# The closing layer norm of a mixture-of-experts step: five row tiles loaded early, nine tiles scaled and shifted by TensorE

## Chip, cores, metric

One core of one Trainium2 chip runs the kernel. The metric is the device time of one execution in microseconds; lower is better. The engines are TensorE (PE, its weight loads PEld), VectorE (DVE), ScalarE (ACT), GpSimd (POOL) and SyncE (SP, which here issues most DMAs).

## What is computed

One layer of a hybrid decoder on 2,048 prompt tokens and 8 sample tokens of 1,024 channels, all in fp32. A combined input projection feeds a gated chunk mixer and a state-space mixer; their outputs go through one projection, a residual and a layer norm. Then 16 experts in four groups, two experts a token, and the last layer norm, which is the part that changes:

```python
x = layer_norm(DEEPNORM_ALPHA * x + mix, ln1_g, ln1_b)
x = layer_norm(DEEPNORM_ALPHA * x + grouped_moe(x, w_router, router_bias, w_gate, w_up, w_down), ln2_g, ln2_b)

def layer_norm(x, g, b):
    mu = x.mean(-1, keepdims=True)
    var = jnp.square(x - mu).mean(-1, keepdims=True)
    return (x - mu) * lax.rsqrt(var + LN_EPS) * g + b
```

## The kernel before

The expert stage walks 48 tiles of 128 gathered rows (`NT`), sorted by expert; lists that aren't full and whole tiles at the end are padding. For each tile GpSimd gathers rows from `x1_dram` (`gather`), TensorE turns them, multiplies by the gate and up weights and by the down weights, ScalarE and VectorE evict the product into `yo` (`result`), and GpSimd adds it to the rows of `acc_dram` by an indirect DMA (`add`, semaphores `added`). `acc_dram` already holds the residual.

The last layer norm works on 17 tiles (`ORDER`: the 8 sample rows, then 16 tiles of 128 prompt rows), which SP loads from `acc_dram` into `zi`. `zi` lies over weight buffers (`wgu` slot 1 and `raw`), and `g2_row` and `b2_row` (the scale and shift vectors, broadcast to all partitions) lie over the gather buffer, so SP first waits until the last tile has been turned (`x_turned`, `prep_done`). Each engine runs its own list in the order of the code and waits on semaphores:

- VectorE: for a tile of kind N the statistics (`bn_stats`, `bn_aggr`, variance, L2326 to L2330), for other kinds only the variance from ScalarE's sum of squares (L2322); then `centre`, one pair of tiles later: (row - mean) x scale in one instruction (L2337, L2339), with the scale vector read from PSUM.
- ScalarE: for the kinds S and U the mean and the sum of squares (`act_stats`, L2456 to L2460), and for N and S the product with 1/std (`scale`, L2471).
- GpSimd: the power -0.5 of two variances (L2178), and for N and S the sum with the shift vector (`shift`, L2170). For kind U VectorE does product and sum itself (L2345).
- SP: a store for each finished tile, in order.

The kinds are `KINDS = "NNNNNNNNNNNSUSUSU"`, a letter a tile. TensorE has no work here.

## Time and profile before

| | |
|---|---|
| runs | 1325.23, 1327.16, 1327.24 us; median 1327.16 us |
| profiled execution, first to last instruction | 1326.7 us |
| busy in it | PE 1197.5, DVE 929.0, ACT 526.3, POOL 479.1 us |
| granted TensorE clock, mean | 0.956 of full |
| last expert product ends | about 1270.5 us from the start |
| last shift ends | 1320.6 us |

The profile is of one execution; its span is what the steps below are measured against. The busy shares are means over stages with different limits: TensorE is busy for 90% of the span and not at all in the last 56 us, in which the layer norm runs.

### The profile page before, as it was taken

The page shows a single profiled execution, that of the slowest core. Times are in us where ns is not written, and L with a number is a line of the kernel's source. Part 1 is how long each engine was busy: PE and PEld are TensorE (multiplying, and loading weights), DVE is VectorE, ACT ScalarE, POOL GpSimd, SP SyncE. Part 2 cuts the span into 40 slices and gives each one's busy share as a digit, 9 for nine tenths or more (in the row PEclk, how much of TensorE's full clock was granted, in tenths as well). Part 3 has the DMA queues.
Part 4 walks back from the last instruction along what each step waited for, and adds up shares of the span by engine and source line. Part 5 has one row for each costly group of instructions (what it writes and reads, how often), then busy time and mean ns, then how long its engine had stood idle before and what let it go on. Part 6 is the DMA issues. An engine that isn't in the chain of part 4 may idle for free. (4 is left out here: it accounts for less than half of the span.)

```text
span 1326.7 us, 24018 instructions
## 1 busy us (share of the span) xinstructions
PE 1197.5 (90%) x7133; PEld 1021.8 (77%) x7134; DVE 929.0 (70%) x2023; ACT 526.3 (40%) x847; POOL 479.1 (36%) x552
## 2 busy tenths in 40 slices
PE   7999999999878889999998778999999999999920
PEld 7997999878767656888787677888887888888820
DVE  3463997468866655568877577777777777777776
ACT  4131110111003353232332125666666666666564
POOL 4008860110030004323222032545454554546457
PEclk9999999999989999999989788999999999999975
DMA  9599684576255332577877665899999789755495
GB/s 255 179 318 281 213 255 120 143 263 223 81 142 153 92 134 71 173 263 252 271 281 264 230 254 206 276 270 288 309 284 302 235 235 314 211 126 102 101 361 214
DMA packets 142834, 290.05 MB, mean 219 GB/s; under 512 B 54632, under 2 KB 71608, under 8 KB 131472
## 3 DMA queue, kind: packets, MB, share of 16 engines
q1 hardware_dynamic: 126320, 231.99, 50.7%
q0 software_dynamic: 15408, 55.12, 17.7%
q10 hardware_dynamic: 1040, 2.10, 0.5%
q8 instruction: 38, 0.62, 0.2%
q14 instruction: 28, 0.23, 0.1%
HBM read 177.90 MB, written 111.13 MB: 218 GB/s over the span
## 5 line engine op out<-in xcount | busy, mean ns | idle before, releaser
L2267 DVE TENSOR_TENSOR wgu<-w_raw,wgu (+1 forms) x192 | 229.7, 1219 | 85.1 <-ACT wgu L2378 83.6
L2532 PE MATMUL p_gu<-wgu,xg_high 128*128 x768 | 246.4, 402 | 8.3 <-DVE xg_low L2260 4.5
L2378 ACT CAST wgu<-w_raw x188 | 192.7, 1052 | 57.1 <-issue 54.0
L2532 PEld LDWEIGHTS p_gu<-wgu,xg_high 128*128 128x128 f32 x768 | 141.6, 191 | 42.3 <-issue 15.1
L2532 PE MATMUL p_gu<-wgu,xg_low 128*128 x384 | 151.7, 395 | 0.0
L2141 POOL TENSOR_TENSOR spare_e<-nothing 128x1 f32<-128x1 f32 x48 | 46.5, 968 | 219.6 <-DVE yo L2286 219.6
L2142 POOL DMA_INDIRECT acc_rows<-yo,si x48 | 112.3, 2340 | 8.7 <-issue 8.7
L1899 PE MATMUL p_out<-w_out_high,mixt_high 128*128 128x512 f32 x256 | 103.5, 404 | 0.0
L1899 PE MATMUL p_out<-w_out_high,mixt_low 128*128 128x512 f32 x256 | 101.6, 397 | 0.0
L1899 PE MATMUL p_out<-w_out_low,mixt_high 128*128 128x512 f32 x256 | 101.5, 396 | 0.0
L2532 PEld LDWEIGHTS p_gu<-wgu,xg_low 128*128 128x128 f32 x384 | 72.9, 190 | 15.8
L2556 PE MATMUL p_d<-wd_high,ht_high 128*128 x192 | 80.2, 418 | 1.3 <-DVE ht_low L2280 1.3
L701 PE MATMUL pxs<-xt_high,w_xs_high 128*128 128x256 f32 x256 | 75.6, 295 | 2.7 <-DVE xt_low L482 2.0
L419 ACT ACTIVATE ya<-pu 128x256 f32<-128x256 f32 x32 | 12.2, 383 | 163.8 <-PE pu L701 163.8
L2556 PE MATMUL p_d<-wd_high,ht_low 128*128 x192 | 75.9, 395 | 0.0
L2556 PE MATMUL p_d<-wd_low,ht_high 128*128 x192 | 75.7, 394 | 0.0
L2260 DVE TENSOR_TENSOR xg_low<-p_xt,xg_high 128x512 fp32r<-128x512 f32 x96 | 61.7, 684 | 16.9 <-ACT xg_high L2365 14.8
L701 PE MATMUL pxs<-xt_high,w_xs_low 128*128 128x256 f32 x256 | 73.2, 286 | 0.0
L701 PE MATMUL pxs<-xt_low,w_xs_high 128*128 128x256 f32 x256 | 73.2, 286 | 0.0
L701 PE MATMUL pu<-xt_high,w_u_high 128*128 128x256 f32 x256 | 72.5, 283 | 0.0
L701 PE MATMUL pu<-xt_low,w_u_high 128*128 128x256 f32 x256 | 72.5, 283 | 0.0
L701 PE MATMUL pu<-xt_high,w_u_low 128*128 128x256 f32 x256 | 72.4, 283 | 0.0
(478 smaller groups left out, 2946.4 us busy)
## 6 DMA issues: line engine op xcount, KB each, us to landing
w_raw<-in_w_gate SPq DMA_DIRECT2D x16, 1024.0 KB
w_raw<-in_w_up SPq DMA_DIRECT2D x16, 1024.0 KB
wd_high<-w_down_high SPq DMA_DIRECT2D x16, 1024.0 KB
wd_low<-w_down_low SPq DMA_DIRECT2D x16, 1024.0 KB
ya_u<-in_w_down SPq DMA_DIRECT2D x46, 256.0 KB, 4.1
w_down_low<-ya_r SPq DMA_DIRECT2D x46, 256.0 KB, 6.7
acc_rows<-ax SPq DMA_DIRECT2D x18, 512.0 KB, 8.0
w_down_high<-yb_r SPq DMA_DIRECT2D x34, 256.0 KB, 7.0
```

The source lines that it names most:

```text
L419: nc.scalar.activation(ya[:, 2 * i:2 * i + 2, f, :], pu[f % 2][:, 0:XH].rearrange("p (t n) -> p t n", n=P), ACT.Gelu_apprx_tanh).then_inc( ...
L701: mm = t.matmul(banks[f % 2][:, 0:XH], (w_hi, w_lo)[h][w][:, k, f * P:(f + 1) * P], xt[x][:, i % 2, k, :], start=(k == 0 and x + h == 0), ...
L1899: mm = t.matmul(po[b][m][0:n, :], mixt[x][:, b, k, 0:n], wo[w][:, k, m * SUP:(m + 1) * SUP], start=(k == 0 and x + w == 0), stop=(k == KD ...
L2141: gp.tensor_tensor(spare[:], nothing[:], nothing[:], ALU.add)
L2142: gp.indirect_dma_start(acc_dram, bass.IndirectOffsetOnAxis(ap=si[:, b:b + 1], axis=0), yo[:, b, :], None, compute_op=ALU.add).then_inc(ad ...
L2260: low = tt(xl[:, b, part, :], pt_x[h], xh[:, b, part, :].bitcast(F32), ALU.subtract)
L2267: low = tt(wgu[:, slot, 1, at], raw[:, slot, at], wgu[:, slot, 0, at].bitcast(F32), ALU.subtract)
L2378: nc.scalar.copy(wgu[:, slot, 0, at], raw[:, slot, at]).then_inc(hi_set, 1)
L2532: mm = t.matmul(pg[b][:, :, :], x[:, b, k, :], w[h][:, k], start=(k == 0 and x is xh and h == 0), stop=(k == KD - 1 and x is xl))
L2556: mm = t.matmul(pd[m][:, :], ht[x][:, b, k, :], w[h][:, k, m * SUP:(m + 1) * SUP], start=(k == 0 and x + h == 0), stop=(k == 1 and x == 1))
```

## The change

Five tiles (the sample rows and prompt tiles 0 to 3) are loaded as soon as the last scatter-add that belongs to real rows has landed, the four prompt tiles to a buffer of their own, `zi_early`. The other twelve are loaded after the scale and shift vectors, as the tail of the expert stage permits. The kinds are now `"NPNQNQNQNQNQNQNQP"`. For N (eight tiles) ScalarE scales and GpSimd shifts as before. For P and Q (nine tiles) GpSimd makes a diagonal matrix of the 1/std values (`spread`), TensorE adds in PSUM the shift vector (ones in two rows times the shift vector, split in a rounded part and the rest, `b_parts`) and the diagonal times the centred row, and ScalarE copies the two halves out (`lift`). VectorE makes the statistics for N and P, ScalarE for Q. Each tile is centred with its own pair, directly after the statistics. The accumulators are `pd` and `pg` in turn.

```diff
+            EARLY = 4
+            zi_early = sb("zi_early", [P, EARLY, D], where=Place(nc, early_at))
+            rows = Place(nc, zi_at)
+            b_high, b_parts = (sb(n, [2, D], F32R, where=rows) for n in ("b_high", "b_parts"))
+            diag = sb("diag", [P, 2, P], where=rows)
...
-            KINDS = "NNNNNNNNNNNSUSUSU"
+            KINDS = "NPNQNQNQNQNQNQNQP"
...
+            def lift_rows(m):
+                return [x[:, :] for x in pd] if m % 2 else [x.rearrange("p m f -> p (m f)") for x in pg]
...
                 sp.wait_ge(te_set, 3)
                 real = [sp.value_load(tab_r[0:1, n:n + 1], min_val=16, max_val=NT * 8) for n in range(2)]
                 for n in range(2):
                     sp.wait_ge(added[n], real[n])
-                for c in (ORDER[n] for n in ARRIVE):
-                    n = tokens(c)
-                    sp.dma_start(zi[0:n, c, :], acc_dram[c * P:c * P + n, :]).then_inc(acc_in[c], 16)
+                rows_in([c for c in ORDER if c < EARLY or c == CH])
+                sp.wait_ge(prep_done, NT)
+                sp.wait_ge(x_turned, NT)
+                for dst, name in ((g2_row, "ln2_g"), (b_both, "ln2_b"), (b2_row, "ln2_b")):
+                    sp.dma_start(dst[:], bass.AP(tensor=a[name].tensor, offset=0, ap=[[0, dst.shape[0]], [1, D]])).then_inc(row2_in, 16)
+                rows_in([c for c in ORDER if EARLY <= c < CH])
...
+                def spread(n):
+                    m = lifts(n)
+                    if m > 2:
+                        gp.wait_ge(lift_prod, m - 2)
+                    gp.tensor_tensor(diag[:, m % 2, :], ident[:], rstd2[:, n:n + 1].broadcast_to([P, P]), ALU.mult).then_inc(diag_set, 1)
...
+                    for m in range(n, n + w):
+                        if m in LIFTED:
+                            spread(m)
+                    for m in range(n - 2, n):
+                        if m >= 0 and m not in LIFTED:
+                            shift(m)
...
+                dve.wait_ge(b_split, 1)
+                stt(b_parts[:], b_high[:].bitcast(F32), less[:, 0:1], b_both[:], ALU.mult, ALU.add).then_inc(b_split, 1)
                 result(NT - 1, 1, False)
...
-                result(NT - 1, 1, False)
                 act.wait_ge(xt_lo, NT)
-                act.wait_ge(row2_in, 32)
+                act.wait_ge(row2_in, 48)
+                nc.scalar.copy(b_high[:], b_both[:]).then_inc(b_split, 1)
                 for h in range(2):
                     nc.scalar.copy(pt_x[h].rearrange("p k n -> p (k n)"), g2_row[:, h * SUP:(h + 1) * SUP]).then_inc(g_set, 1)
-                act.wait_ge(h_set, NT)
-                for h in range(2):
-                    nc.scalar.copy(pg[h].rearrange("p m f -> p (m f)"), b2_row[:, h * SUP:(h + 1) * SUP]).then_inc(g_set, 1)
+                result(NT - 1, 1, False)
...
+                def lift(n):
+                    m, row = lifts(n), row_of(ORDER[n])
+                    act.wait_ge(lift_prod, m)
+                    for h, part in enumerate(lift_rows(m)):
+                        nc.scalar.copy(row[:, h * SUP:(h + 1) * SUP], part).then_inc(lifted, 1)
...
+                for n, cs in PAIRED:
+                    for m in range(n, n + len(cs)):
+                        if m not in LIFTED:
+                            scale(m)
+                    for m in range(n - 2, n):
+                        if m in LIFTED:
+                            lift(m)
                     for m in AHEAD[n // 2 + 2:n // 2 + 3]:
                         act_stats(m)
...
+                for m, n in enumerate(LIFTED, 1):
+                    if m > 2:
+                        pe.wait_ge(lifted, 2 * (m - 2))
+                    for h, part in enumerate(lift_rows(m)):
+                        t.matmul(part, ones2[0:2, :], b_parts[:, h * SUP:(h + 1) * SUP], start=True, stop=False)
+                    pe.wait_ge(diag_set, m)
+                    pe.wait_ge(centred, n + 1)
+                    for h, part in enumerate(lift_rows(m)):
+                        mm = t.matmul(part, diag[:, m % 2, :], row_of(ORDER[n])[:, h * SUP:(h + 1) * SUP], start=False, stop=True)
+                    mm.then_inc(lift_prod, 1)
```

Left out of the diff: `ones2` moves to a place that lives until the end, and one more GpSimd constant (`less`, 0 and -1 on two partitions) is made in the stage before.

GpSimd's list in the layer norm before, from its first root on (`rstd` is the root, `zi<-zi,b_row` the shift):

```order
L2178 TENSOR_TENSOR rstd_8271<-var_8270,half_8276 128x2 x2
L2170 TENSOR_TENSOR zi<-zi,b_row 8x1024
L2170 TENSOR_TENSOR zi<-zi,b_row 128x1024
L2178 TENSOR_TENSOR rstd_8271<-var_8270,half_8276 128x2
L2170 TENSOR_TENSOR zi<-zi,b_row 128x1024 x2
L2178 TENSOR_TENSOR rstd_8271<-var_8270,half_8276 128x2
L2170 TENSOR_TENSOR zi<-zi,b_row 128x1024 x2
```

The same place in the changed kernel (`diag` is the new diagonal):

```order
L2207 TENSOR_TENSOR rstd_8273<-var_8272,half_8278 128x2
L2199 TENSOR_TENSOR diag<-ident,rstd_8273 128x128
L2207 TENSOR_TENSOR rstd_8273<-var_8272,half_8278 128x2
L2199 TENSOR_TENSOR diag<-ident,rstd_8273 128x128
L2193 TENSOR_TENSOR zi<-zi,b_row 8x1024
L2207 TENSOR_TENSOR rstd_8273<-var_8272,half_8278 128x2
L2199 TENSOR_TENSOR diag<-ident,rstd_8273 128x128
L2193 TENSOR_TENSOR zi_early<-zi_early,b_row 128x1024
```

A pair of tiles had one root and two shifts on GpSimd; it now has a root, a diagonal and one shift.

SP's list before, from the last weight load on (`tab_r` holds the counts of real tiles, ISA rows read them into registers):

```order
L2100 DMA g_row<-in_ln_g 128x1024
L2100 DMA b_row<-in_ln_b 128x1024
L2102 TENSOR_LOAD tab_r
L2102 ISA x2
L2102 TENSOR_LOAD tab_r
L2102 ISA x2
L2107 DMA zi<-acc_rows 8x1024
L2107 DMA zi<-acc_rows 128x1024 x16
```

The same place in the changed kernel:

```order
L2121 TENSOR_LOAD tab_r
L2121 ISA x2
L2121 TENSOR_LOAD tab_r
L2121 ISA x2
L2118 DMA zi<-acc_rows 8x1024
L2118 DMA zi_early<-acc_rows 128x1024 x4
L2128 DMA g_row<-in_ln_g 128x1024
L2128 DMA b_both<-in_ln_b 2x1024
L2128 DMA b_row<-in_ln_b 128x1024
L2118 DMA zi<-acc_rows 128x1024 x12
```

The register loads and five of the 17 tile loads moved ahead of the two vectors and of the wait for the end of the expert stage; twelve tile loads stay behind them.

TensorE's list ends before with the last expert product; in the changed kernel these rows follow it (`ones` and `b_parts` the shift vector, `diag` the scaled identity, `p_d` and `p_gu` the accumulators):

```order
L2624 MATMUL p_d<-b_parts,ones_6088 128x512 x2
L2628 MATMUL p_d<-zi_early,diag 128x512 x2
L2624 MATMUL p_gu<-b_parts,ones_6088 128x512 x2
L2628 MATMUL p_gu<-zi_early,diag 128x512 x2
L2624 MATMUL p_d<-b_parts,ones_6088 128x512 x2
L2628 MATMUL p_d<-zi,diag 128x512 x2
```

Nine such groups of four products stand there, on two sets of accumulators in turn.

## Rows read from the trace of the kernel before

**Rows 1.** Busy time by stretch: us, busy us of each engine (instructions), clock, DMA share, GB/s.

```profile
1276.00:1278.00 2.00, 0.00 (x0) 0.00 (x0) 1.92 (x7) 1.94 (x4) 0.23 (x1) 0.50 1.08 336
...
1300.00:1310.00 10.00, 0.00 (x0) 0.00 (x0) 7.02 (x11) 6.17 (x9) 10.00 (x7) 0.50 0.47 193
```

**Rows 2.** The chain that ended last, from 1298: start, us, what.

```profile
1298.32 4.68 POOL zi L2170 x2
...
1318.24 2.35 POOL zi L2170
```

**Rows 3.** Timeline of ScalarE and VectorE: start, us, instruction, idle before.

```profile
1270.51 0.58 ACT L2421 COPY yo<-p_d 128x512 f32<-128x512 f32 x1 [3.76 <-PE p_d L2556]
1270.51 0.69 DVE L2286 COPY yo<-p_d 128x512 f32<-128x512 f32 x1 [3.30 <-PE p_d L2556]
...
1273.07 1.05 ACT L2456 ACTIVATE junk<-zi 128x1024 f32<-128x1024 f32 x1
...
1275.75 1.06 ACT L2456 ACTIVATE junk<-zi 128x1024 f32<-128x1024 f32 x1
...
1291.45 2.32 ACT L2471 ACTIVATE zi<-zi,rstd 128x1024 f32<-128x1024 f32 x2 [0.77 <-DVE zi L2337]
```

**Rows 4.** Timeline of VectorE from 1294: start, us, instruction.

```profile
1294.08 1.28 DVE L2326 BATCH_NORM_STATS2 st<-zi 128x6 f32<-128x512 f32 x2
...
1295.71 2.46 DVE L2337 SCALAR_TENSOR_TENSOR zi<-zi,ag,p_xt 128x1024 f32<-128x1024 f32 x2
...
1298.09 1.28 DVE L2326 BATCH_NORM_STATS2 st<-zi 128x6 f32<-128x512 f32 x2
```

**Rows 5.** Groups by line in the layer norm: busy, mean ns, idle before.

```profile
L2178 POOL TENSOR_TENSOR rstd<-var,half 128x2 f32<-128x2 f32 x8 | 5.6, 698 | 3.4 <-DVE var L2330 3.4
...
L2322 DVE TENSOR_SCALAR var<-ssq 128x1 f32<-128x1 f32 x6 | 0.7, 146 | 0.0
```

**Rows 6.** Groups by line on GpSimd, whole kernel.

```profile
L376 POOL TENSOR_TENSOR tq<-c_ni,p_im 128x256 f32 x14 | 9.6, 684 | 0.0
...
L2151 POOL TENSOR_TENSOR tilehot<-hot,gate_k 128x384 f32<-128x384 f32 x1 | 3.0, 3007 | 0.0
```

**Rows 7.** Timeline of TensorE: start, us, instruction.

```profile
487.98 1.02 PE L1435 MATMUL p_y<-yb,k_lag 128*128 128x512 f32 x2
488.84 0.60 PE L1459 MATMUL p_turn<-ident,h 128*8 128x128 f32 x4
...
804.34 0.40 PE L2532 MATMUL p_gu<-wgu,xg_low 128*128 x1
804.57 1.03 PE L2532 MATMUL p_gu<-wgu,xg_high 128*128 x2
805.40 0.63 PE L2532 MATMUL p_gu<-wgu,xg_low 128*128 x1
```

**Rows 8.** SP's waits and issues; a wait of VectorE; scatter-adds and their landing.

```profile
SPq L2098 <- PE p_xt L2517: 92.0, 1, 92.0
...
1255.22 0.47 SPq L2100 DMA_DIRECT2D b_row<-in_ln_b  x1
...
1258.19 19.50 SPq L2107 DMA_DIRECT2D zi<-acc_rows  x17
...
1282.79 1.29 DVE L2326 BATCH_NORM_STATS2 st<-zi 128x6 f32<-128x512 f32 x2 [1.10 <-DMA zi<-acc_rows]
...
L2142 POOL DMA_INDIRECT acc_rows<-yo,si x48: 1562/2400/2444, 828.8 to 1272.0; - x48
...
DMA to landing us min/median/max: 5.7/11.8/20.3
```

**Rows 9.** Busy time by stretch, TensorE busy (first column after us) and its clock.

```profile
460.00:464.00 4.00, 2.28 (x19) 1.41 (x15) 0.09 (x1) 2.63 (x5) 0.00 (x0) 1.00 0.00 0
...
804.00:808.00 4.00, 4.00 (x12) 3.11 (x12) 3.52 (x4) 3.98 (x5) 0.49 (x2) 0.57 1.01 413
...
808.00:810.00 2.00, 2.00 (x10) 1.68 (x9) 1.11 (x1) 0.34 (x1) 0.00 (x0) 1.00 0.97 395
```

More of the change, by code:

```diff
@@ L1510, in hybrid_step @@
         padrow, ones_e = sb("padrow", [P, NT], where=steady), sb("ones_e", [P, E], where=steady)
-        below, ones2 = (sb(n, [P, P], F32R, where=steady) for n in ("below", "ones2"))
+        below = sb("below", [P, P], F32R, where=steady)
+        late_ones = Place(nc, base - P * 4 - 32)
+        ones2, less = sb("ones2", [P, P], F32R, where=late_ones), sb("less", [2, 1], where=late_ones)
+        assert late_ones.at <= base
         reset = sb("reset", [P, E, TILES], where=steady)
@@ L2029, in hybrid_step, with shifts, lifts @@
             ORDER = [CH, *range(CH)]
-            KINDS = "NNNNNNNNNNNSUSUSU"
-            AHEAD = [n for n in range(TILES) if KINDS[n] != "N"]
-            ARRIVE = [0, 1]
-            for n in range(2, TILES):
-                if KINDS[n] == "N":
-                    ARRIVE += [*AHEAD[len(ARRIVE) // 2 - 1:len(ARRIVE) // 2], n]
-            ARRIVE = list(dict.fromkeys(ARRIVE + AHEAD))
-            assert sorted(ARRIVE) == list(range(TILES)) and len(KINDS) == TILES
-            def finished(n):
-                of = "U" if KINDS[n] == "U" else "NS"
-                return sum(k in of for k in KINDS[:n + 1])
+            KINDS = "NPNQNQNQNQNQNQNQP"
+            LIFTED = [n for n in range(TILES) if KINDS[n] in "PQ"]
+            AHEAD = [n for n in range(TILES) if KINDS[n] in "SQ"]
+            assert len(KINDS) == TILES
+            def shifts(n):
+                return sum(k in "NS" for k in KINDS[:n + 1])
+            def lifts(n):
+                return sum(k in "PQ" for k in KINDS[:n + 1])
             def by_act(n):
-                return sum(k != "N" for k in KINDS[:n + 1])
+                return sum(k in "SQ" for k in KINDS[:n + 1])
+            def lift_rows(m):
+                return [x[:, :] for x in pd] if m % 2 else [x.rearrange("p m f -> p (m f)") for x in pg]
             PAIRED = [(n, ORDER[n:n + 2]) for n in range(0, TILES, 2)]
@@ L2095, in _, with rows_in @@
                     down_landed(e)
-                sp.wait_ge(prep_done, NT)
-                sp.wait_ge(x_turned, NT)
-                for dst, name in ((g2_row, "ln2_g"), (b2_row, "ln2_b")):
-                    sp.dma_start(dst[:], bass.AP(tensor=a[name].tensor, offset=0, ap=[[0, P], [1, D]])).then_inc(row2_in, 16)
+                def rows_in(cs):
+                    for c in cs:
+                        n = tokens(c)
+                        sp.dma_start(row_of(c), acc_dram[c * P:c * P + n, :]).then_inc(acc_in[c], 16)
                 sp.wait_ge(te_set, 3)
@@ L2164, in _, with shift @@
                     add(NT - GS + b, b % 2, False)
-                def shift(n, c):
-                    if KINDS[n] == "U":
-                        return
-                    r = tokens(c)
-                    gp.wait_ge(scaled, finished(n))
-                    gp.tensor_tensor(zi[0:r, c, :], zi[0:r, c, :], b2_row[0:r, :], ALU.add).then_inc(shifted, 1)
+                def shift(n):
+                    r, row = tokens(ORDER[n]), row_of(ORDER[n])
+                    gp.wait_ge(scaled, shifts(n))
+                    gp.tensor_tensor(row, row, b2_row[0:r, :], ALU.add).then_inc(shifted, 1)
+                def spread(n):
[3 more added lines that the diff above has]
+                    gp.tensor_tensor(diag[:, m % 2, :], ident[:], rstd2[:, n:n + 1].broadcast_to([P, P]), ALU.mult).then_inc(diag_set, 1)
                 gp.memset(half2[:], -0.5).then_inc(half_set, 1)
                 gp.wait_ge(half_set, 1)
-                gp.wait_ge(row2_in, 32)
-                for n, cs in PAIRED:
+                gp.wait_ge(row2_in, 48)
+                for i, (n, cs) in enumerate(PAIRED):
                     w = len(cs)
@@ L2178, in _ @@
                     gp.tensor_tensor(rstd2[:, n:n + w], var2[:, n:n + w], half2[:, 0:w], ALU.pow).then_inc(rstd_set, 1)
[L2179 to L2181 removed]
+                    gp.wait_ge(rstd_set, i + 1)
+                    for m in range(n, n + w):
[4 more added lines that the diff above has]
+                            shift(m)
                 n, cs = PAIRED[-1]
[L2183 to L2184 removed]
+                for m in range(n, n + len(cs)):
+                    if m not in LIFTED:
+                        shift(m)
                 for n in range(2):
```

102 lines of the change are left out of this document (51 added, 51 removed).

## The prediction, made before the run

> **What bounds the kernel now.** I read the stretches first, then the chain, then the single rows. The table of stretches [rows 1] is to show which engine is full in the closing normalisation: at 1276 to 1278 VectorE 1.92 and ScalarE 1.94 of 2 us, GpSimd 0.23; at 1300 to 1310 GpSimd 10.00 of 10 against VectorE 7.02 and ScalarE 6.17, with the DMA share at 0.47. TensorE has no work in either. The chain that ended last [rows 2] says the same by name: from 1298.3 to the end it is GpSimd's shifts, two at a time in 4.68 us (2.34 each), with a root between. The last shift starts at 1318.24 and takes 2.35, so the arithmetic is over at 1320.6; 6.1 us of store and closing follow to the end of the span at 1326.7. So the stretch that counts begins when the last expert tile is evicted and ends with GpSimd; a second limit may lie just behind it, since VectorE and ScalarE are the full ones early in it.
>
> That stretch starts at 1271.2 for VectorE and 1271.1 for ScalarE: both evict the last product at 1270.51, after idle times of 3.30 and 3.76 us [rows 3].
>
> **Prices in the old order.** VectorE [rows 4]: from a tile's statistics at 1294.08 to the centring at 1295.71 are 1.63 us; two centrings, 1295.71 to 1298.09, take 2.38, so 1.19 each. A variance from ScalarE's squares is 0.15 [rows 5]. ScalarE [rows 3]: one set of statistics every 2.68 us (1273.07 to 1275.75), two scalings in 2.32 (1.16 each), an eviction of 512 columns 0.58. GpSimd: 0.70 a root [rows 5], 2.34 a shift.
>
> **The change part by part.** (1) Six of 14 shifts leave GpSimd: 6 x 2.34 = 14.0 us. (2) The three tiles that VectorE finished itself stop doing so: 6 halves at some 0.6 each (half a centring), 3.6 us; it also has one tile less of statistics (10, not 11). (3) ScalarE scales 8 tiles, not 14, but evicts 9 lifted tiles (two copies, 1.16 each) and does statistics for 7 tiles, not 6. Two copies of the shift row into PSUM (1.2 us by that eviction) go. (4) Centring follows the statistics of its own pair; it needs only the mean, so nothing new waits.
>
> New engine totals from 1271. VectorE: 10 x 1.63 + 7 x 0.15 + 17 x 1.19 = 16.3 + 1.0 + 20.2 = 37.5, thus to 1308.7 without a gap. ScalarE: 7 x 2.68 + 8 x 1.16 + 9 x 1.16 = 38.5, to 1309.6; its statistics run two tiles ahead, and the last set, behind five scalings and four lifts, is done near 1300.3, while VectorE asks for it at 1303.3: 3 us of slack. GpSimd: 8 x 2.34 + 9 x 0.70 plus nine new diagonals. A pair takes VectorE 1.63 + 0.15 + 2.38 = 4.16; GpSimd 0.70 + 2.34 + one diagonal.
>
> The diagonal (128x128, one operand broadcast) is not in the trace. The rows around it are the 128x256 product at 0.68, by elements 0.34, and the broadcast product of 128x384, 3.01 whole or by elements 1.0 [rows 6]; the first is my lower bound, 3.01 the upper. I take 0.4, since size and plain layout are nearest to the 0.68 row. GpSimd's pair is then 3.44, inside 4.16. At 1.0 it is 4.04, still inside, and adds 0.6 at the end.
>
> TensorE, idle before, now gets 2 x 512 columns of a two-row product and 2 x 512 columns of a full fp32 product for each of 9 tiles. At the full level a 512-column product in the rounded fp32 form starts 0.23 after the one before (804.34 to 804.57); at the lower, 0.415 (two from 804.57 to 805.40). The gate products of the state-space part are full fp32, 512 columns, and their two records take 0.86 at the full level (487.98 to 488.84) [rows 7]. A lift is 2 x 0.23 + 2 x 0.86 = 2.2 us at 2.4 GHz; at 1.2 GHz I price fp32 as four of the 0.415, so 2 x 0.415 + 2 x 1.66 = 4.15.
>
> The row for fp32 is 3.7 times the rounded form. The Trainium skill's page Perfetto Trace Analysis, section Engine Utilization, halves TensorE's rate for FP32_LOW_HIGH; read as the rule for this form it gives 0.47 a product, and the end 0.8 us earlier. The row is this kernel's own, so the sum keeps 0.86.
>
> (5) Loads. SP reached its long wait (92.0 us, for the last turn of an expert tile) about 1162; now it first waits for the last real scatter-add, then loads five tiles to places of their own. Scatter-adds start 828.8 to 1272.0, 47 steps of 9.43 [rows 8]. 2,056 tokens with two experts each are 4,112 rows, 32.1 lists of 128, plus on average half a list for each of 16 experts: about 40 of the 48. The fortieth is added near 1197; with the median 11.8 us of landing that leaves some 46 us before the two rows are due at 1255. The five tiles are there when VectorE starts. Of the rest, twelve tiles come behind the two rows, and the two register loads that lay between the issue of the shift row (1255.22, 0.47 long) and 1258.19 are gone: 2 us sooner. Pace: VectorE waited 1.10 us until 1282.79 for the tenth tile of the old order, that is two rows of half a megabyte each and nine tiles as large in 28 us from 1255, 2.6 us apiece. The two rows land by 1260.5, the first of the twelve near 1263, wanted at 1273.8; the last near 1291, wanted at 1305.8. Arrival stops mattering, which by the 1.10 us was little.
>
> (6) The split of the shift row (a copy of 1024 elements on ScalarE, at most its 1.05 [rows 3], and a product on VectorE, 1.2 like a centring) and the two copies of the scale row (1.16) now come ahead of the last eviction. I cost them at nothing: they fit in the idle 3.76 and 3.30 us, which begin at 1266.7, six microseconds after the rows land. Were they late, VectorE's, ScalarE's and TensorE's starts would move one for one. The iota and the moved constants lie in an earlier stage; a fraction of a microsecond, taken as nothing.
>
> **The sum.** VectorE's last centring ends at 1308.7. Behind it come one fp32 pair 1.72, two copies 1.16 and about 0.2 of handing over: 1311.8 if TensorE is at 2.4 GHz and on time. It won't be for all of it. The clock is at 0.50 from 1276 to 1278 [rows 1], when the first lift is due (1277). It came back under unbroken work (804 to 808: 4.00 us busy, 0.57 as the mean; 808 to 810: 1.00), and it held 1.00 with 2.28 of 4 us busy at 460 to 464 [rows 9]. Lifts at the full level fill 2.2 of 4.16, which resembles the second row. Near the end, TensorE waits for accumulators that ScalarE frees, a longer hole, so some of the last three lifts probably run low. Of the bounds 0 and 4.4 (the first rival) I take 1.7: 1313.5. With 6.1 behind it the span is 1319.6 against 1326.7, a gain of 7.1. The profiled span is 0.46 below the median of the runs, 1327.16; the same gap carried over gives **1320.1**.
>
> **Rivals.** *TensorE low throughout.* Nine lifts of 4.15 from 1277 (the first without its two-row product) end at 1313.5 at best, near 1315 with the waits for accumulators; 1316.2 with the copies, 1322.3 with the tail: **1322.8**. For it: the clock is low when the lifts begin. Against: 4.15 of 4.16 us is unbroken work, and under that it rose. The Trainium skill, TensorE: Matmul & The Clock Gate, section HAM oscillation — how this bites in real kernels, tells of a kernel whose bursts between waits each began on the lower clock; by that rule this rival would be the case. The trace has rows for either side.
>
> *GpSimd stays the bound (slower).* If the diagonal costs like the whole broadcast row, 3.01, a pair on GpSimd is 0.70 + 3.01 + 2.34 = 6.05; eight pairs from the first root at 1274.6, the first without a shift, reach 1320.7; the lone last tile adds root and diagonal (0.55 + 3.01), product and copies (3.1): 1327.4, with the tail 1333.5: **1334**. Nine diagonals lie in that chain, so from about 2.25 us each the change loses. Against: that row wrote into an interleaved table and had three times the elements.
>
> *The early load isn't early.* If the last real tile were the 47th, its scatter-add (1262.6 by the pace) would land at 1274.4 and SP, which takes its queue in order, would issue the two rows 19 us late, so that they land at 1280, and the split, the scale copies and the last eviction behind them begin the stretch some 12 us late: **1332**. Up to the 45th it costs nothing. Against: 40 lists are expected.
>
> *DMA.* Three stores close together at the end instead of two could add the 1.3 us that half a megabyte takes at the 413 GB/s of 804 to 808 [rows 9]; it is inside the range, not a case.
>
> **Chances.** Forecast case (VectorE's program sets the end, 1318.7 to 1321.5) 0.64; TensorE low 0.20; GpSimd bound 0.06; early load late 0.03; the rest, spread over both sides, 0.07. A change of 0.2% is 2.7 us here, about what a measurement can tell. Faster takes the first two and a little of the rest: 0.86; within 0.2% 0.07; slower 0.07. Eight in ten: from 1317.0 (all lifts at 2.4 GHz, 1318.4, less run-to-run 1.4) to 1324.3 (low throughout and 1.5 more).
>
> **What would show it.** Right: VectorE without idle from 1271 to about 1309; GpSimd's pairs around 3.4 us with waits for VectorE; loads of five tiles before 1254; fp32 lift products of 0.86 or 1.66 a piece; the chain's last steps TensorE, ScalarE, a store. Wrong: GpSimd still in the chain after 1300, ScalarE waiting over 3 us for lifts early on, any wait of VectorE for a tile, or TensorE's lift beyond 4.8 us, from where nine in a row from 1277 eat the whole gain.

## The result, and the profile after

The changed kernel takes 1317.1 us (median of 4 runs, 1314.67 to 1319.07) where the kernel before, on the same chip, takes 1326.4 (4 runs, 1325.23 to 1327.24): ratio 0.9926, 95% interval 0.9909 to 0.9943, 9.3 us by the medians. The forecast was 1320.1. The direction was right, and so was the source of the gain; the gain was forecast some 2 us too small, and the path by which the kernel ends was taken wrongly.

The profiled execution took 1316.68 us, its span (first to last instruction) 1314.9. First the table of busy time by stretch (us, busy us of TensorE, its weight loads, VectorE, ScalarE, GpSimd with instruction counts, granted clock, DMA share, GB/s), which answers to [rows 1]:

```profile
1270.00:1280.00 10.00, 5.22 (x8) 1.97 (x8) 9.77 (x21) 9.71 (x19) 6.18 (x7) 0.66 1.05 309
1280.00:1290.00 10.00, 7.13 (x18) 2.61 (x16) 9.77 (x23) 9.81 (x18) 8.06 (x10) 1.00 0.77 315
1290.00:1300.00 10.00, 6.73 (x14) 2.15 (x12) 9.85 (x19) 9.81 (x18) 8.68 (x7) 0.82 0.56 229
1300.00:1310.00 10.00, 8.76 (x17) 3.12 (x16) 5.92 (x13) 5.33 (x9) 7.13 (x7) 0.84 0.72 289
```

VectorE and ScalarE are now the full engines up to 1300, GpSimd is not full anywhere, and TensorE's granted clock, as the mean of a stretch, is 0.66, 1.00, 0.82 and 0.84: it moves between its two levels. The chain of instructions that ended last, which was GpSimd's shifts in [rows 2], now ends so (start, us, what):

```profile
1298.36 0.60 ACT zi L2498
...
1299.00 1.22 PE p_d L2624 x2
1300.22 3.38 PE p_d L2628 x4
...
1306.84 1.93 PE p_d L2628 x4
...
1308.80 0.59 ACT zi L2498
```

No shift is left in it. From 1299 to 1308.8 TensorE runs without a gap (L2624 the shift row, L2628 diagonal times row), one pair of products took 3.38 us, VectorE's last centring was over at 1306.07, and TensorE came to it at 1306.84.

But this chain holds only the engines' instructions, and the span ends with the stores. GpSimd's last three instructions, SP's last three stores (tiles 14 and 15 together, then 16), and the busy tenths of the DMA engines, 0.2 us a digit from 1307 on:

```profile
1304.96 0.56 POOL L2207 TENSOR_TENSOR rstd<-var,half 128x1 f32<-128x1 f32 x1 [0.50 <-DVE var L2367]
1305.60 0.40 POOL L2199 TENSOR_TENSOR diag<-ident,rstd 128x128 f32<-128x128 f32 x1
1305.96 2.35 POOL L2193 TENSOR_TENSOR zi<-zi,b_row 128x1024 f32<-128x1024 f32 x1
```

```profile
1308.34 0.81 SPq L2138 DMA_DIRECT2D out_y_prompt<-zi  x2
1309.90 0.33 SPq L2138 DMA_DIRECT2D out_y_prompt<-zi  x1
```

```profile
DMA  9898500000399999989999999999991000000000
```

SP stores in the order of the tiles. Tile 15's copies were over at 1307.30, but its store stands behind that of tile 14, which waits for GpSimd's last shift, over at 1308.31. The three stores then keep the DMA engines full from 1309.2 to 1313.0, and the last one, for which the last lift and its copies (over at 1309.87) were needed, comes in its turn. GpSimd's groups by line (busy, mean ns, idle before and its releaser), against [rows 5, 6]:

```profile
L2193 POOL TENSOR_TENSOR zi<-zi,b_row 128x1024 f32<-128x1024 f32 x5 | 11.8, 2365 | 0.0
L2207 POOL TENSOR_TENSOR rstd<-var,half 128x2 f32<-128x2 f32 x8 | 5.6, 700 | 7.0 <-DVE var L2359 6.1 <-DVE var L2367 0.9
L2199 POOL TENSOR_TENSOR diag<-ident,rstd 128x128 f32<-128x128 f32 x9 | 3.6, 401 | 0.7
```

The diagonal, which no row of before showed, takes 0.40 us, and GpSimd now waits 7.0 us for VectorE's variances ahead of its eight paired roots. TensorE's timeline, against [rows 7]:

```profile
1274.89 3.75 PE L2628 MATMUL p_d<-zi_early,diag 128*128 128x512 f32 x4 [4.78 <-DVE zi_early L2376]
...
1283.04 1.95 PE L2628 MATMUL p_d<-zi,diag 128*128 128x512 f32 x4 [0.86 <-DVE zi L2374]
...
1300.15 3.46 PE L2628 MATMUL p_d<-zi,diag 128*128 128x512 f32 x4
...
1306.78 1.98 PE L2628 MATMUL p_d<-zi,diag 128*128 128x512 f32 x4
```

Four records are the two products of a lift: 1.95 to 1.98 at the full level, 3.75 at the lower.

Time can now be split at three points: VectorE's first statistics, the end of its last centring, the end of the last arithmetic. I call the first part VectorE's list, the first two together the stretch, and what follows to the end of the span the rest. The column "all" is stretch and rest, and "from shift" counts from the end of GpSimd's last shift to the end of the span. The table holds every profile of this study; a ratio is that of the runs to the runs of before on the same chip.

| kernel | start | list | behind it | stretch | rest | all | from shift | median us | ratio (95%) |
|---|---|---|---|---|---|---|---|---|---|
| before | 1271.12 | | | 49.5 | 6.1 | 55.6 | 6.1 | 1326.4 | |
| before again (e11) | 1266.74 | | | 49.9 | 6.1 | 56.0 | 6.1 | 1325.92 | 0.9994 (0.9983 to 1.0005) |
| changed | 1269.08 | 37.0 | 3.8 | 40.8 | 5.0 | 45.8 | 6.6 | 1317.1 | 0.9926 (0.9909 to 0.9943) |
| changed again (e5) | 1272.11 | 37.0 | 3.2 | 40.2 | 5.7 | 45.9 | 6.7 | 1317.8 | 0.9917 (0.9894 to 0.9940) |
| e1 rows late | 1269.67 | 37.0 | 4.2 | 41.2 | 5.8 | 47.0 | 6.7 | 1317.69 | 0.9942 (0.9927 to 0.9958) |
| e2 idle products | 1273.86 | 37.9 | 9.6 | 47.6 | 4.0 | 51.5 | 8.6 | 1325.3 | 1.0002 (0.9977 to 1.0026) |
| e3 no lifts | 1272.28 | 37.0 | 15.9 | 52.9 | 6.1 | 59.0 | 6.1 | 1331.05 | 1.0038 (1.0022 to 1.0054) |
| e4 diagonals twice | 1265.55 | 37.0 | 3.4 | 40.4 | 5.7 | 46.2 | 6.6 | 1318.57 | 0.9957 (0.9944 to 0.9970) |
| e6 last in halves | 1271.55 | 37.1 | 4.4 | 41.5 | 4.4 | 46.0 | 6.7 | 1318.78 | 0.9930 (0.9906 to 0.9953) |
| e7 short lifts | 1268.51 | 37.0 | 2.5 | 39.4 | 6.4 | 45.9 | 6.7 | 1317.52 | 0.9926 (0.9901 to 0.9951) |
| e8 last by GpSimd | 1270.80 | 37.0 | 4.2 | 41.2 | 6.1 | 47.3 | 6.1 | 1318.74 | 0.9935 (0.9917 to 0.9953) |
| e9 moved | 1266.31 | 35.6 | 3.9 | 39.5 | 5.9 | 45.4 | 6.7 | 1315.84 | 0.9931 (0.9917 to 0.9944) |
| e10 one shift more | 1268.19 | 37.1 | 6.4 | 43.5 | 4.1 | 47.6 | 6.7 | 1318.66 | 0.9950 (0.9933 to 0.9966) |
| e12 products ahead | 1270.47 | 37.1 | 4.4 | 41.5 | 6.1 | 47.6 | 6.6 | 1318.55 | 0.9931 (0.9910 to 0.9951) |
| e13 hole closed | 1271.15 | 37.1 | 5.3 | 42.4 | 5.2 | 47.7 | 6.7 | 1317.85 | 0.9922 (0.9903 to 0.9941) |
| e14 full rows | 1269.10 | 37.1 | 4.2 | 41.3 | 6.4 | 47.7 | 6.7 | 1317.71 | 0.9939 (0.9920 to 0.9958) |

An interval is some 2 us wide to each side, so the ratios part only e2, e3 and the kernel before from the others, and e4 by a hair from some of them. Below that, the parts of the span are the measure, one profile each. The list is 37.0 or 37.1 in all kernels that leave it as it is (37.9 in e2).

The last column is the steadiest. In the eleven profiles in which ScalarE's last copies end 0.2 to 2.6 us behind GpSimd's last shift, the span ends 6.6 to 6.7 us behind that shift, wherever the copies lie. Only in e2, where they end 4.7 us behind it, it is 8.6. So the changed kernel's end hangs on GpSimd's last shift and the stores behind it, and "stretch" by itself does not measure a gain.

### The profile page after: what moved, and what is told of

It is laid out like the page before. It is cut to its first block and busy times, and to the rows that moved or that the text cites. A ratio compares the mean times of both kernels' runs of the same rounds, so it can differ in the third digit from the quotient of the medians.

```text
span 1314.9 us, 24146 instructions
## 1 busy us (share of the span) xinstructions
PE 1223.9 (93%) x7187; PEld 1030.1 (78%) x7188; DVE 922.9 (70%) x2014; ACT 531.6 (40%) x863; POOL 470.5 (36%) x556
```

## The experiments

**Which engine's relief gave the gain.** The theory: the shifts taken off GpSimd. The rivals: the early loads, or GpSimd still at the end. e1 issues all row loads late:

```diff
-                rows_in([c for c in ORDER if c < EARLY or c == CH])
...
-                rows_in([c for c in ORDER if EARLY <= c < CH])
+                rows_in(ORDER)
```

> The changed kernel, with all 17 tile loads issued after the small rows, as before the change, and none early; the places of the tiles and everything else stay. By the theory that the gain comes from the shifts taken off GpSimd: the same time within 0.5 us (1317.1, ratio to the changed kernel 1.000), since 17 loads from 1253.9 us land by about 1272 in the order in which they are used, a tile is used each 2.2 us from 1269 on, and VectorE waits for no tile. By the rival that the early loads carry a part of the gain: 1.1 to 3 us slower (1318.2 to 1320), with a wait of VectorE or ScalarE for a load of zi.

Measured: stretch 41.2, time 1317.69. VectorE waited for no tile. ScalarE did, twice, 2.1 us in all (its waits: engine, line, releaser, us, times, longest):

```profile
ACT junk L2479 <- DMA zi<-acc_rows: 2.1, 2, 1.5
```

The wait did not vanish: ScalarE's scalings came late, GpSimd's shifts waited 3.4 us for them in three places (nowhere in the changed kernel), and the last shift ended 3.4 us behind the list, not 2.2. From start to the end of the span are 47.0 us against 45.8 and 45.9. So by the profiles the early loads carry 1.2 us of the 10, as the rival had it, through ScalarE and GpSimd and not through VectorE; the ratios (2 us apart) don't part the two kernels.

e3 takes the lifts out and leaves the rest of the change:

```diff
-            KINDS = "NPNQNQNQNQNQNQNQP"
+            KINDS = "NNNSNSNSNSNSNSNSN"
```

> The changed kernel with no tile finished by TensorE: the nine lifted tiles are scaled by ScalarE and shifted by GpSimd like the others (17 shifts on GpSimd), their sums stay where they were (7 by ScalarE, 10 by VectorE); early loads, the centring in the same pair and the places of the tiles stay. By the theory that the shifts on GpSimd set the end: 17 shifts of 2.37 us and 9 roots of 0.68 are 46.4 us from the first root at about 1273, so the last shift ends at about 1319.5, and with 5 to 6 us behind it the time is 1325 to 1326, 8 to 9 us slower than the changed kernel and level with the kernel before. By the rival that the early loads, the earlier centring and VectorE's shorter list give the gain: 1317 to 1319.

Measured: 1331.05, above the kernel before, and a stretch of 52.9. The stretches of e3 (columns as above):

```profile
1290.00:1300.00 10.00, 0.00 (x0) 0.00 (x0) 9.77 (x24) 9.61 (x16) 9.84 (x7) 0.50 0.43 175
...
1310.00:1320.00 10.00, 0.00 (x0) 0.00 (x0) 0.00 (x0) 3.33 (x3) 9.84 (x6) 0.50 0.52 211
```

VectorE's list is 37.0 as in the changed kernel and over by 1309.26; GpSimd is full to 1325.18. So VectorE's shorter list, the early loads and the earlier centring give nothing by themselves: without the lifts the same list ends 15.9 us before the arithmetic does. My figure was 5 us too low. Some 3.3 us of it are a wait ahead of GpSimd's second root, behind which the first shift stands: that shift began 8.3 us into the stretch, and from there 17 shifts and 7 roots took the 44.6 us that their prices give. Another 1.6 are the time of an execution outside its span (1332.9 against 1331.3), of which my figure held half a microsecond at most.

e4 asks how near GpSimd is to its limit (each diagonal is made once more, to a place that nobody reads):

```diff
+                    gp.tensor_tensor(diag[:, m + 1, :], ident[:], rstd2[:, n:n + 1].broadcast_to([P, P]), ALU.mult)
                     gp.tensor_tensor(diag[:, m % 2, :], ident[:], rstd2[:, n:n + 1].broadcast_to([P, P]), ALU.mult).then_inc(diag_set, 1)
```

> The changed kernel, with each diagonal made twice on GpSimd (nine more instructions of 0.40 us, 3.6 us in all; the extra one goes to a place that nobody reads). By the theory that GpSimd no longer sets the end (it waited 7.5 us in all for VectorE's variances): the same within 0.5 us. By the rival that GpSimd still sets the end: 3.6 us slower (1320.7). Between them, if only the diagonal's lateness within a pair counts: 0.4 us slower.

Measured: list 37.0, stretch 40.4. GpSimd's idle time ahead of its paired roots fell from 7.0 to 4.6 us:

```profile
L2208 POOL TENSOR_TENSOR rstd<-var,half 128x2 f32<-128x2 f32 x8 | 5.6, 698 | 4.6 <-DVE var L2360 3.7 <-DVE var L2368 0.9
```

The waits took most of the 3.6 us up, so GpSimd's list as a whole does not set the end. Its last shift does: behind the last root one diagonal more moved it from 2.2 to 2.6 us behind the list, and the end of the span from 45.8 and 45.9 to 46.2. That is the middle one of my three cases. The median is 0.9 us above that of e1 on the same chip, and the ratio's interval lies above that of the changed kernel; the profile shows 0.3 of it, and a microsecond stays unexplained.

**Start and stretch between executions.** e5 and e11 repeat the two kernels.

> The changed kernel once more, with nothing altered. The stretch is counted here from VectorE's first statistics to the end of the last arithmetic: 49.5 us in the kernel before, 40.8 in the changed one. By the theory that the last normalisation starts 2.0 us earlier only by the spread between executions (1265.6 to 1273.9 us in the profiles of kernels with the same work ahead of it), the start lies anywhere in 1265 to 1274, the stretch is again 40.8 within 0.5, and the time is 1315 to 1319. By the rival that the change itself brings an earlier start, it lies at 1269 within 0.5.

> The kernel before, unaltered, for a second profile. If the start of the last normalisation moves by the spread alone, it lies in 1265 to 1274 again and the stretch from it to the last shift's end is 49.5 within 0.5, with 6.1 behind it. If the stretch itself moves by a microsecond or more between executions, the 8.7 us read from two profiles is no measure of the change.

Measured: the changed kernel started at 1272.11 (1269.08 before), the kernel before at 1266.74 (1271.12). So the 2.0 us earlier start in the first pair of profiles is spread; over all profiles it goes from 1265.55 to 1273.86. The stretch holds: 49.5 and 49.9 before, 40.8 and 40.2 after, and from start to the end of the span 55.6 and 56.0 against 45.8 and 45.9, a gain of 10. The chain of e5:

```profile
1307.77 0.15 DVE var L2367
1307.92 1.20 DVEq L119
1309.12 0.14 issue
1309.25 1.97 PE p_d L2628 x4
...
1311.24 0.59 ACT zi L2498
```

Here TensorE was free when the last centring ended, and the last lift began 0.14 behind it: 3.2 us to the end of the copies, where the first profile had 3.8. The span did not end sooner for it: the rest was 5.7 and not 5.0.

**TensorE's part.** e2 gives TensorE more work, so that it doesn't idle:

```diff
+                fill(24)
                 for m, n in enumerate(LIFTED, 1):
...
                     mm.then_inc(lift_prod, 1)
+                    fill(8 if m < len(LIFTED) else 0)
```

(`fill(k)` issues k products of `ones2[0:2]` by 256 columns of `b_parts`.)

> The changed kernel, with extra products of 2 rows x 256 columns into a PSUM tile that nobody reads any more: 24 ahead of the first lift and 8 behind each but the last, so that TensorE is not idle between lifts. All lifts should then show 1.95 us for their four records in place of 3.75 and 3.46 for two of them. By the theory that the lower clock holds the end only where TensorE runs back to back behind the last tiles: 0.7 us faster (VectorE's last centring ends at 1306.07, and the last lift's large products begin at once and not at 1306.84), 1316.4. By the rival that the lower clock costs its whole allowance: 1.7 us or more faster (1315.4 or below). By the rival that the clock is hidden: the same within 0.3. If the extra products get in the lifts' way: slower by up to 1 us.

Measured: 1325.3, all of the gain lost. The stretches of e2:

```profile
1280.00:1290.00 10.00, 10.00 (x19) 4.28 (x18) 9.77 (x23) 8.49 (x15) 7.41 (x7) 0.50 0.93 326
1290.00:1300.00 10.00, 10.00 (x25) 6.00 (x26) 9.84 (x19) 8.06 (x14) 6.88 (x7) 0.50 0.49 199
1300.00:1310.00 10.00, 10.00 (x34) 4.79 (x33) 8.99 (x18) 8.28 (x15) 6.22 (x7) 0.89 0.44 183
```

The clock fell in a pause ahead of the first lift and then stood at 0.50 for two whole stretches in which TensorE was busy all the time. At that level eight small products take 1.9 us from start to start and a lift 4.7, 6.6 against the 4.1 of VectorE's pair: TensorE became the bound, the case that the prediction held as its first rival, made worse by my own products. My last case had the direction, but 1 us at most. The runs scatter as no other kernel's do, and by the clock: of twelve the fastest took 1316.88 us at a mean granted clock of 0.968, the slowest 1334.55 at 0.956. So the loss goes with the clock and not with the extra products as such: in the profile the same mixture ran at 1.00 from 1304 on, and small products and lift then took 3.5 us, less than VectorE's pair.

e7 goes the other way and cuts the large products to a quarter of their columns:

```diff
-                        mm = t.matmul(part, diag[:, m % 2, :], row_of(ORDER[n])[:, h * SUP:(h + 1) * SUP], start=False, stop=True)
+                        mm = t.matmul(part[:, 0:P], diag[:, m % 2, :], row_of(ORDER[n])[:, h * SUP:h * SUP + P], start=False, stop=True)
```

> The changed kernel with the lift's large products cut to the first 128 of each 512 columns (three quarters of the scaled row are left out of the nine lifted tiles; the shift rows and the copies stay whole). A lift then takes about 0.5 us at the full level in place of 1.95, and 1 in place of 3.75 at the lower one. By the theory that VectorE's list sets the end and TensorE only adds the last lift and what it is late (0.7 us): the stretch falls by 1.5 to 2.2 us (40.8 to 38.6 to 39.3), 1.5 to 2.2 us faster. By the rival that TensorE is the bound over the whole stretch (its lifts with the lower clock): 4 us or more faster. By the rival that ScalarE's list holds the end: 0 to 0.5 us.

(Three quarters of the scaled row are left out of the lifted tiles.) Measured: stretch 39.4, that is 0.8 to 1.4 below the changed kernel, with the list at 37.0. A stretch of it:

```profile
1290.00:1300.00 10.00, 5.38 (x15) 3.26 (x15) 9.80 (x21) 9.81 (x18) 8.54 (x7) 0.50 0.57 236
```

With short bursts the clock stayed at 0.50 from 1274 to the end, and still the last lift took only 1.21 us. So TensorE's whole part in the stretch is the last lift and some tenths of lateness; it is no bound of it. And it has no part in the time: from start to the end of the span e7 takes 45.9 us like the changed kernel (45.8 and 45.9), 6.7 of them behind GpSimd's last shift, and its ratio is the same.

e6 works the last tile in halves, so that centring, lift, copy and store overlap (of its edit the centring):

```diff
+                        for h in range(2):
+                            at = slice(h * SUP, (h + 1) * SUP)
+                            stt(row[:, at], row[:, at], by, g[:, at], op, ALU.mult).then_inc(centred, 1)
```

> The changed kernel with the last tile worked in two halves of 512 columns: VectorE centres the one, then the other, TensorE lifts the first as soon as it is centred, ScalarE copies each as it is done, and each half is stored by itself. If the end is the chain centring, lift, copy, store of the last tile: the stretch falls by 0.5 (TensorE at the lower level and back to back behind the tiles before) to 1.5 us (TensorE free), from 40.8 to 39.3 to 40.3, and the rest behind it by up to 0.7 us, since the last store is half as long: 1 to 2 us faster, 1315 to 1316. By the rival that TensorE's products of the tiles ahead hold the end: the stretch falls by 0.5 at most.

Measured: 4.4 behind the list, no gain in the stretch. As its rival had it, TensorE was late: the lift before ran at the lower level (3.75 us) until 1309.6, VectorE had been done at 1308.67. From start to the end of the span it took the same 46.0. e10 keeps the halves and takes a lift away there (`KINDS` ends in "NSNQP" in place of "NQNQP").

> The halves of e6, and the lift of tile 13 given back to GpSimd (eight lifts, nine shifts; ScalarE scales it in place of copying it out). By the theory that in e6 TensorE, back to back behind the tiles ahead, took the halves' gain: with a lift less there the last two products begin as soon as VectorE has centred a half, 2.0 to 2.9 us stand behind the last centring in place of 4.4, and the stretch is 38.9 to 39.8. GpSimd's last shift (tile 14) comes 1.95 us later less its waits of 0.5 in a pair, by 1309 to 1310 on the clock of the changed kernel's profile, and does not set the end. By the rival that GpSimd is near its limit: its last shift ends last, the stretch is 41 or more.

Measured: worse, 6.4 us behind the list. TensorE's timeline of e10:

```profile
1302.50 3.75 PE L2644 MATMUL p_d<-zi,diag 128*128 128x512 f32 x4 [3.50 <-DVE zi L2384]
...
1307.33 3.78 PE L2644 MATMUL p_gu<-zi,diag 128*128 128x512 f32 x4
```

With less to do TensorE waited 3.50 us, and both last lifts came at the lower level. Was it the pause? (Tiles are numbered by their place in the order; the next three keep e10's edit.) e12 puts 16 of e2's products behind the lift of tile 11, e13 puts 30 directly ahead of the lift of tile 15 (`fill(30 if n == 15 else 0)` behind the two-row products), e14 has 16 identity products (128 rows) in the place of the 30.

> The kernel of e10 (halves, eight lifts) with sixteen of e2's small products in the one hole ahead of its last two lifts, where TensorE waited 3.50 us for VectorE and came out of it at the lower clock (3.75, 1.22 and 3.78 us for the last two lifts, which then held the end, stretch 43.5). At e2's price of 0.14 us each they take 2.3 us, so about 1.2 us of the hole is left. By the theory that the hole lets the clock fall: the last two lifts' products take 1.95 each, about 3.9 us come off the end and the stretch is 39.3 to 40.0. By the rival that small products don't hold the clock (in e2 it fell in spite of them and stayed down under unbroken work): the last two lifts take 3.4 to 3.8 again and the stretch is 43 to 44.

Measured: 41.5. The products ended early and a pause of 3.66 us stayed open behind them; the clock fell in it, the next lift took 3.75, the last one 1.98.

> The kernel of e10 (halves, eight lifts) with thirty of the small products placed behind the two-row products of the last lift but one, so that they fill the hole itself. In e12 they lay ahead of those products and a hole of 3.66 us stayed behind them, in which the clock fell from 1.00 to 0.50; the last lift but one then took 3.75 us. At 0.142 each thirty take 4.3 of the 5.0 to 5.5 us between the lift of tile 11 and the centring of tile 15. By the theory that the hole lets the clock fall: the granted clock stays at 1.00 to the end if it is there when they begin, the last two lifts take 1.95 to 1.98 each, and the stretch is 39.3 to 40.0 (43.5 in e10, 41.5 in e12). By the rival that these products do not hold the clock, or that it is low by then for another reason: they take 0.25 each, 7.5 in all, end 2 us or more behind VectorE's centring, and the stretch is 43 or more.

> The kernel of e13, with sixteen fp32 products of the 128x128 identity with itself in the place of the thirty products of two rows. The kernel has 160 of these at 767.9 to 799.0, 0.195 us each, so sixteen take 3.1 of the 3.5 us ahead of the last lift but one. In e13 the hole was closed and the clock fell all the same, from 1.00 to 0.50 at 1304, while TensorE was busy 4.00 of 4 us with products of two rows. By the theory that products of two rows count for little and those of all rows hold the clock: 1.00 to the end if it is 1.00 when they begin, the last two lifts at 1.95 to 1.98, and a stretch of 39.3 to 40.0. By the rival that the clock falls there whatever TensorE does: the last lift but one takes 3.4 to 3.8 again and the stretch is 41.5 or more. If the clock is at 0.50 already when they begin, the run tells nothing.

Measured: 42.4 in e13 and 41.3 in e14. The stretches of e13, and then TensorE's timeline of e14:

```profile
1302.00:1306.00 4.00, 4.00 (x29) 4.00 (x27) 3.92 (x9) 3.22 (x5) 3.50 (x4) 0.74 0.87 356
1306.00:1310.00 4.00, 4.00 (x6) 1.25 (x5) 2.18 (x6) 0.00 (x0) 3.92 (x5) 0.50 0.46 189
```

```profile
1299.68 5.47 PE L2636 MATMUL p_ht<-ident 128*128 128x128 f32 x32
1304.98 1.88 PE L2649 MATMUL p_d<-zi,diag 128*128 128x512 f32 x4
...
1307.82 1.98 PE L2649 MATMUL p_gu<-zi,diag 128*128 128x512 f32 x4 [0.30 <-POOL diag L2205]
```

In e13 the clock fell from 1.00 to 0.50 while TensorE was busy 4.00 of 4 us with the two-row products. So the clock can fall without the long pause ahead of the lift; that theory falls as it stood. (TensorE had still waited 1.46 us for an accumulator, until 1301.08, and in e14 1.80, until 1299.02.) In e14 the clock fell at 1300 too (0.55 and 0.60 in the two stretches of 2 us from 1300 to 1304), but was back at 1.00 when the lifts came. Both ran at the full level, and now GpSimd, with its nine shifts, was late with the last diagonal. Whether the kind of product decides is not shown: in e2 one mixture stood at 0.50 until 1302 and at 1.00 from 1304 on, and the fall in e14 itself is unexplained. It stays open.

For the time it makes no difference. The arithmetic of e10, e12, e13 and e14 ends 41.3 to 43.5 us from the start, the span of all four 47.6 to 47.7. With a shift more, GpSimd's last one ends 3.8 to 3.9 us behind the list, where the changed kernel has 2.2, and the stores follow 6.6 to 6.7 us long. e10's rival had GpSimd as the limit, and that is what was measured, though its shift is not the last arithmetic.

**What ends last, and the rest.** e8 gives the last tile to GpSimd (`KINDS` ends in "QN").

> The changed kernel with the last tile scaled by ScalarE and shifted by GpSimd in place of the lift (eight lifts, nine shifts). Behind VectorE's last centring stand then 1.15 us of scaling and 2.35 of shift, 3.6 with the gaps, where the lift and its copies took 3.8, if GpSimd has done the tile before by then: the stretch is 40.6 within 0.5. GpSimd's root and last shift but one (0.56 and 2.35 us) end by about 1308.0, so the last shift starts at once or 0.7 us late. By the rival that GpSimd still sets the end, the added shift comes on top: 42.5 to 43. Behind the last arithmetic the kernel before had 6.1 us and the changed one 5.0: if this goes by the engine that ends last, it is 6.1 here, and if by TensorE's late arrival at the closing barrier (1.0 us before, 0.2 after), 5.0 to 5.5.

Measured: stretch 41.2, rest 6.1, 47.3 in all. SyncE's waits at the end, of the changed kernel and then of e8:

```profile
SPq L119 <- DMA out_y_prompt<-zi: 3.3, 1, 3.3
...
SPq L123 <- PEq L123: 0.9, 1, 0.9
SPq L119 <- PEq L119: 0.2, 1, 0.2
```

```profile
SPq L119 <- DMA out_y_prompt<-zi: 2.6, 1, 2.6
SPq L119 <- PEq L119: 2.0, 1, 2.0
SPq L123 <- PEq L123: 0.9, 1, 0.9
```

Behind the landing of the last store SyncE waits for the closing barrier. That wait is 1.0 in both profiles of the kernel before, 2.0 in e8 and 2.3 in e3, where GpSimd's shift ends last, and 0.2 wherever ScalarE's copies do. TensorE had worked to 1309.25 in e8, so its idleness isn't it: it goes by the engine that ends last, and with GpSimd last the span ends 6.1 us behind it whatever the wait. Why the barrier waits longer behind GpSimd no run shows. With ScalarE last the rest is 4.0 to 6.4, by how far the last copy lies behind tile 14's shift, for whose store those of tiles 15 and 16 wait: 4.1 in e10, where it is 2.6 us, 6.4 in e7, where the shift (1307.73) and the copy (1307.95) end together.

**Can it be bettered?** e9 shortens VectorE's list (with e6's halves; the scaling of two tiles goes from ScalarE to GpSimd):

```diff
-            KINDS = "NPNQNQNQNQNQNQNQP"
+            KINDS = "NPNQNQNQNQNQNQNQQ"
+            BY_POOL = [0, 6]
...
+                            gp.tensor_tensor(row, row, rstd2[0:r, m:m + 1].broadcast_to([r, D]), ALU.mult).then_inc(b_split, 1)
```

> The halves of e6, and VectorE's list made shorter: the last tile's sums go from VectorE (two statistics, aggregate, variance: 1.55 us) to ScalarE (2.65 us), and ScalarE gives the scaling of tiles 0 and 6 (1.15 us each) to GpSimd (two products of 128x1024, about 2.4 us each, 4.7 in all; it waited 7.5 us in all and 2.8 in the first piece). By the theory that VectorE's list sets the end: the list falls from 36.9 to 35.4, the stretch to 37.8 to 39.8 (2.4 to 4.4 us behind the last centring, as e7 and e6 had them), and with 4.4 behind it the time is 1.5 to 3.5 us under the changed kernel. By the rival that TensorE's products of the last four lifts hold the end whatever VectorE does: the stretch stays at 40.2 to 41.5. By the rival that GpSimd has no room: the stretch is over 41.5, with waits for diagonals.

Measured: list 35.6, 3.9 behind it, stretch 39.5, as the theory had it, and the lowest median of all, 1315.84. Two pieces of its chain, and GpSimd's last root:

```profile
1293.97 0.06 DVE var L2377
1294.03 2.38 DVE zi L2396 x2
```

```profile
1301.65 0.56 POOL L2220 TENSOR_TENSOR rstd<-var,half 128x1 f32<-128x1 f32 x1
```

The list fell by 1.4 us and the stretch with it, but from start to the end of the span it is 45.4 against 45.8 and 45.9. In the changed kernel GpSimd's last root waits 0.50 us for VectorE's last variance, so VectorE's list sets the last shift and by it the end. Here the root waits for nothing: GpSimd has become the limit, and its last shift ends 3.1 us behind the list in place of 2.2. The ratio does not part e9 from the changed kernel. What no run tries is to store tile 15, whose copies are over first, ahead of tile 14; in the changed kernel's first profile the DMA engines stood still from 1308.0 to 1309.0.

## Why the prediction was right in direction and too small

The sum had four steps from the start of the stretch to the end of the span, and the two profiles of the changed kernel answer them one by one.

*Start, 1271.2.* 1269.1 and 1272.1. Spread; nothing to correct.

*VectorE's list, 37.5.* 37.0 in both, without idle as forecast. The half microsecond is the seven variances from ScalarE's squares: I took their length, 0.15 [rows 5], but the next instruction on VectorE starts 0.06 after such a one starts (1293.97 to 1294.03 in the chain of e9 above); 7 x 0.09 is 0.6.

*Behind the last centring, 4.8, and the rest, 6.1.* 3.8 and 5.0 in the first profile, 3.2 and 5.7 in the second: 8.8 and 8.9 for 10.9. **The step that failed is the path taken here, and with it the allowance of 1.7 us for TensorE's lower clock.** The sum let the end go from the last centring by the last lift and its copies to one store. The lift and copies by themselves were right: the pair of fp32 products was priced 1.72 and took 1.93 to 1.97, the copies 1.16 and took 1.08, the handing over came to 0.16: 3.2 in all for 3.08. But the end goes by GpSimd: its last shift is over 2.2 us behind the centring, and three stores and the closing take 6.6 to 6.7 from there, 8.8 to 8.9. The prediction saw the three stores (its note on the DMA) and added nothing for them; it had GpSimd only as a rival that fills the whole stretch. TensorE was late by 0.6 us in the first profile and not at all in the second, and either way the span took 45.8 and 45.9; with the short lifts of e7 it took 45.9 too. So the allowance measured nothing at the end of the span; without it the sum has 9.2 for the 8.8 and 8.9.

The reason given for the allowance is not shown either. In the first profile TensorE waited 1.17 us for an accumulator, until 1294.3, and the clock fell during the next lift (2.71 us, then 3.46); in e12 and e14 it waited the same 1.17 us there and the next lift took 1.95.

Together 0.5 and 2.0 to 2.1: from the first statistics to the end of the span I had 48.4 us, and 45.8 and 45.9 were measured. Luck hid a part of it. To come from the span to the runs' time the prediction added 0.46, one execution's span against the median of the runs; in the fifteen profiled executions since, the time is 1.5 to 2.4 us above the execution's own span, 1.8 in the changed kernel's first. That 1.3 us too little stood against a sum that was 4.7 us too long for the first profile (2.1 of them the start) and 1.6 for the second.

What held: the diagonal at 0.40, so that GpSimd's rival (from 2.25 us each) was never near; the early loads in place long before, the second wait of SyncE being over by 1252.8; the split of the shift row and the two copies inside the idle time ahead of the last eviction; VectorE waiting for no tile. Had all loads stayed late, arrival would have mattered for ScalarE, by 1.2 us at the end of the span (e1); the prediction, which asked for VectorE alone, called it little.

*TensorE low throughout*, the first rival, was not the case: the granted clock was 1.00 from 1280 to 1290, and six of the nine lifts' large products came at 1.95 to 1.98 with waits of up to 1.45 us between them. The Trainium skill, TensorE: Matmul & The Clock Gate, section HAM oscillation — how this bites in real kernels, tells of a kernel in which every burst of products behind a wait for a DMA began on the lower clock; those waits are longer than the ones between the lifts here, so the prediction took too much from it. This case's traces have both: behind waits of 4.78, 3.50 (e10) and 3.66 us (e12) a lift took 3.75 us, behind the waits of up to 1.45 us in the changed kernel 1.95 or 1.96 three times, and then 2.71 and 3.46. For the price of fp32 the trace decides against halving, which the Trainium skill gives in Perfetto Trace Analysis, section Engine Utilization: a product of 512 columns took 0.98 us (1.95 for two), not the 0.47 that the prediction worked out by that rule.

## What to carry to other kernels

When work leaves the engine that sets the end, find the next full engine's list and add its steps by the time from start to start, not by their lengths; here that list was right to 0.5 us and everything uncertain lay in the few microseconds behind it. Follow every engine's last result from there through its store to the end of the span: the instruction that ends last need not be the one that counts, when its store waits behind others. A helper engine's lower clock is paid only where its lateness reaches that path. And measure a change to the end of the span; four kernels here whose arithmetic ends 2.2 us apart end within 0.1.

## What the hardware showed unexpectedly

TensorE's granted clock stayed at 0.50 from 1280 to 1300 in e2 with TensorE busy 10.00 of 10 us in both stretches, and fell to 0.50 in e13 while it was busy 4.00 of 4, so busy time does not foretell it; the last lifts of nearly the same program took 1.9 to 3.8 us each. GpSimd's 128x1024 product with a broadcast operand took 1.90 us (e9), less than its 2.37 for the sum of two full tiles.
